# A decoder layer on one core: gate and up of FFN2, half 1, as seven products of 256 tokens

### What does this kernel compute?

```python
def swiglu(x, w_gate, w_up, w_down):
    return (jax.nn.silu(x @ w_gate) * (x @ w_up)) @ w_down
...
f = swiglu(rms_norm(x, ffn2_pre_g[l]), ffn2_w_gate[l], ffn2_w_up[l], ffn2_w_down[l])
x = x + 0.5 * rms_norm(f, ffn2_post_g[l])
```

### What was edited?

FFN2 of half 1 is written anew. The first five blocks (`C2`) are made as before, but their activations go to DRAM, as FFN1's do. The other 17 go through `strassen(1)`. It is the scheme above with the tokens of half 1 cut into two quarters of 256, so one product is 12 matmuls of 256 columns, over the same 128 x 512 weight blocks. DVE's additions and multiplications and ACT's copies out of the banks become 256 wide (`part2`). The split of the activation stays 512 wide and is done once a block instead of twice (`st_act_hi2`, `st_act_lo2`). The sums of activations are made by a new job (`combine2_job`), placed ahead of `norm(6)` while the first five blocks run, and POOL first joins hi and lo again for it (`whole2`, 16 additions of 128 x 256). Then one down product over all 22 blocks runs (`end_rows`). It keeps eight accumulators, the four `A` and the four `SB` banks, reads the activations back from DRAM in pairs of blocks, and closes the left 512 output columns two groups ahead of the right ones. The end reads these banks directly: `res_cz` and its additions are gone.

```diff
+C2 = 5
...
+END_PARTS = [("e", PAIRS, TT, "")]
+END_ORDER = [(j, ch) for j in range(PAIRS - 2) for ch in range(2)] + [(j, ch) for ch in range(2) for j in (PAIRS - 2, PAIRS - 1)]
...
-STAGES += list(ffn_stages(1, 1, 0, 4))
+STAGES += [("up110", up_parts(C2)), ("dn11", END_PARTS)]
...
+NS2 = N_FF - C2
+FIRST_T = (0, NST, NST + NS2)
...
+LAST_UP2 = START["up110"] + 2 * C2 - 1
+LAST = (LAST_UP, LAST_UP2)
+HELD = tuple(i + n for i in LAST for n in (1, 2))
...
+        combo2 = [(at(f"t{a}_hi", [P, TT, HT], HA + 8 * a * K, F32R), at(f"t{a}_lo", [P, TT, HT], HA + (8 * a + 4) * K, F32R))
+                  for a in range(4)]
+        whole2 = at("whole2", [P, TT, 4, HT], CZ)
+        summed2 = at("summed2", [P, 2, 4, HT], CZ + 24 * K)
+        part2 = at("part2", [P, 4, HT], HC + 24 * K)
...
+                k += 0 if i == 0 else TT
+                if ph:
+                    half = slice(HT * (i == 6), HT * (i == 6) + HT)
+                    return hb[0][:, k, half], hb[1][:, k, half]
                 op = hb if i == 6 else ha
-                k += 0 if i == 0 else TT
                 return op[0][:, k, :], op[1][:, k, :]
-            hi, lo = combo[{1: 0, 2: 1, 4: 2, 5: 3}[i]]
+            hi, lo = (combo, combo2)[ph][{1: 0, 2: 1, 4: 2, 5: 3}[i]]
             return hi[:, k, :], lo[:, k, :]
 
...
             dn(3)
-            for c in range(4):
-                up(1, c, 0, CH[c])
-                dn(c)
+            for j in range(C2):
+                up(1, 0, j, j + 1)
+                if j >= 3:
+                    up_store(2, j - 3, ACT2 + j - 3)
+            sp.wait_ge(w_lo_ok, LAST_UP2)
+            st_load(NST)
+            for j in range(C2 - 3, C2 - 1):
+                up_store(2, j, ACT2 + j)
+            sp.wait_ge(w_lo_ok, LAST_UP2 + 1)
+            sp.wait_ge(pe_done, DONE[LAST_UP2 - 2])
+            st_load(NST + 1)
+            up_store(2, C2 - 1, ACT2 + C2 - 1)
+            end_t = FIRST_T[2]
+            for tile in range(NST + 2, end_t):
+                sp.wait_ge(st_lo, 7 * (tile - 1))
+                st_load(tile)
+                st_store2(tile - 2)
+
+            def end_rows(j, ch):
+                load(rview, wrows(t["ffn2_w_down"], 2 * j * P, ch * TOK))
+
+            for slot in range(2):
+                sp.wait_ge(act_stored[slot], 16 * (N_FF + 2))
+            act_load(2, 0, None)
+            act_load(2, 1, None)
+            st_store2(end_t - 2)
+            sp.wait_ge(st_lo, 7 * end_t)
+            g0 = g[0]
+            end_rows(0, 0)
+            end_rows(0, 1)
+            st_store2(end_t - 1)
+            end_rows(1, 0)
+            for slot in range(2):
+                sp.wait_ge(act_stored[slot], 16 * (N_FF + N_FF // 2))
+            act_load(2, 2, None)
+            end_rows(1, 1)
+            for n, (j, ch) in enumerate(END_ORDER[4:]):
+                end_rows(j, ch)
+                if n % 2 == 0 and n // 2 + 3 < PAIRS:
+                    act_load(2, n // 2 + 3, g0 + 2 * (n // 2 - 1) + 1 if n >= 2 else None)
             assert g[0] == NG
 
 
...
+                    kk, half = k + TT * (a % 2), slice(HT * (a // 2), HT * (a // 2) + HT)
+                    pool.tensor_tensor(whole2[:, k, a, :], hb[0][:, kk, half].bitcast(F32), hb[1][:, kk, half].bitcast(F32),
+                                       ALU.add).then_inc(whole_ok, 1)
             for _ in norm(6, None):
                 pass
...
+            def strassen(ph):
 
                 for n in range(3):
-                    bank_free(BANK[LAST_UP] + 1 + n)
-                for q in range(NQ):
+                    bank_free(BANK[LAST[ph]] + 1 + n)
+                for q in range(7 * FIRST_T[ph], 7 * FIRST_T[ph + 1]):
...
                     pe.wait_ge(st_lo, q + 1)
-                    if q == 1:
-                        pe.wait_ge(combo_lo, 4 * TT)
-                    if i == 0 and tile >= 2:
+                    if i == 1 and nth == 0:
+                        pe.wait_ge(combo_lo, 4 * TT * (ph + 1))
+                    if i == 0 and nth >= 2:
                         pe.wait_ge(st_added, by_dve(tile - 2, "gate0"))
-                    elif i == 1 and tile:
+                    elif i == 1 and nth:
                         pe.wait_ge(st_copied, by_act(tile - 1, "gate1"))
                     elif i == 2:
...
+            def end_rows():
+
+                def rows_of(i, j, tt, out):
+                    ts = slice(tt * P, (tt + 1) * P)
+                    m = 3 * PAIRS + j
+                    hi, lo = rview(w_hi, i), rview(w_lo, i)
+                    for k in range(2):
+                        kk = 2 * j + k
+                        xh, xl = act_in[:, act_slot(m), k, 0, ts], act_in[:, act_slot(m), k, 1, ts]
+                        pe.matmul(out, xh, hi[:, k, :], start=(kk == 0), stop=False)
+                        pe.matmul(out, xl, hi[:, k, :], start=False, stop=False)
+                        last = pe.matmul(out, xh, lo[:, k, :], start=False, stop=(kk == 2 * PAIRS - 1))
+                    return last
+
+                for n, (j, ch) in enumerate(END_ORDER[:-2]):
+                    i = g[0]
+                    g[0] += 1
+                    m = 3 * PAIRS + j
+                    pe.wait_ge(w_lo_ok, i + 1)
+                    if ch == 0:
+                        pe.wait_ge(act_landed[m % 2], 32 * (m // 2 + 1))
+                    if n == 0:
+                        pe.wait_ge(st_added, by_dve(FIRST_T[2] - 1, "up0"))
+                        pe.wait_ge(st_copied, by_act(FIRST_T[2] - 1, "gate1"))
+                    for tt in range(TT):
+                        done = rows_of(i, j, tt, (SB[tt] if ch else A[tt])[:])
+                        if tt == TT - 1 or n == 2 * PAIRS - 3:
+                            done.then_inc(pe_done, 1)
+                i = g[0]
+                g[0] += 2
+                pe.wait_ge(w_lo_ok, i + 2)
+                for tt in range(TT):
...
+            def st_act_hi2(tile):
+
+                j = C2 + tile - NST
+                act.wait_ge(st_added, by_dve(tile, "prod1"))
+                act.wait_ge(act_stored[j % 2], 16 * (N_FF + j // 2))
+                act.activation(act_out[:, j % 2, 0, :], flat(part2[:, U2C:P5C + 1, :]), ACT.Copy).then_inc(act_hi_ok, 1)
...
+            def combine2_job():
+
+                yield from idle(COMBINE2_LEAD)
+                act.wait_ge(pe_done, DONE[START["dn103"] - 1])
+                for k in range(TT):
+                    yield
+                    yield
+                    act.wait_ge(summed_ok, 4 * (TT + k) + 4)
+                    for a in range(4):
+                        act.activation(combo2[a][0][:, k, :], summed2[:, k % 2, a, :], ACT.Copy).then_inc(combo_hi, 1)
...
+                j = C2 + tile - NST
+                dve.wait_ge(act_hi_ok, act2_of(tile))
+                dve.tensor_tensor(act_out[:, j % 2, 1, :], flat(part2[:, U2C:P5C + 1, :]), act_out[:, j % 2, 0, :].bitcast(F32),
+                                  ALU.subtract).then_inc(act_lo_ok, 1)
+
...
+                        if ph == 0:
+                            st_act_lo_of(tile - 1, 0)
                         st_prod_of(tile - 1, 1)
-                    elif i == 1 and tile:
-                        st_act_lo_of(tile - 1, 1)
+                    elif i == 1 and nth:
+                        if ph:
+                            st_act_lo2(tile - 1)
+                        else:
+                            st_act_lo_of(tile - 1, 1)
                     elif i == 4:
                         st_add(tile, P1C, 2, 4, "p1")
                     elif i == 5:
                         st_add(tile, P5C, 0, 5, "p5")
                     elif i == 6:
-                        if q == NQ - 1:
-                            dve.wait_ge(st_pe, NQ - 1)
-                            split(HELD[0], True)
+                        if q == q1 - 1:
+                            dve.wait_ge(st_pe, q1 - 1)
+                            split(LAST[ph] + 1, True)
                         st_add(tile, U2C, 1, 6, "u2")
-                    if 3 <= q + 3 < NQ:
+                    if q + 3 < q1:
                         st_split(q + 3)
-                    if q + 4 < NQ and (q + 4) % 7 in TURN_OF_T:
+                    if q + 4 < q1 and (q + 4) % 7 in TURN_OF_T:
                         st_sum(q + 4)
                     if i == 6:
                         st_prod_of(tile, 0)
-                dve.wait_ge(st_pe, NQ)
-                split(HELD[1], True)
-                st_act_lo_of(NST - 1, 0)
-                st_prod_of(NST - 1, 1)
-                st_act_lo_of(NST - 1, 1)
+                dve.wait_ge(st_pe, q1)
+                split(LAST[ph] + 2, True)
+                last = FIRST_T[ph + 1] - 1
+                if ph:
+                    st_prod_of(last, 1)
+                    st_act_lo2(last)
+                    return
+                st_act_lo_of(last, 0)
+                st_prod_of(last, 1)
+                st_act_lo_of(last, 1)
                 blk[0] += 2 * NST
 
...
```

(38 more changed lines are left out.)

241 lines of the change are left out of this document (142 added, 99 removed).

### What did one profiled run look like?

How to read it: one execution, slowest core, us unless ns; L and a number is a source line. 1 busy time by engine, 2 the same in 40 slices (tenths; PEclk the granted TensorE clock), 3 DMA queues, 4 the chain that set the end, 5 groups by cost and what they waited for, 6 DMA issues and landing times.

```text
span 2399.8 us, 34239 instructions
## 1 busy us (share of the span) xinstructions
PE 2358.5 (98%) x13608; PEld 1953.0 (81%) x13608; DVE 1313.8 (55%) x2240; ACT 1003.9 (42%) x1695; POOL 451.2 (19%) x611
## 2 busy tenths in 40 slices
PE   8999999999999999999999999999999999999997
PEld 7788888888877778888788777888888888888886
DVE  6766666534676554469655565455363546333334
ACT  7544444314343223455334443686254344222222
POOL 3020000062004333231212332431020112000001
PEclk9999999999999999999999999999999999999998
DMA  8433333684533459654253421764342444433331
GB/s 272 150 106 116 113 106 108 231 284 132 159 79 105 160 203 278 187 175 124 80 138 126 133 85 61 180 152 120 105 149 79 128 130 163 159 97 97 97 97 69
DMA packets 312735, 332.00 MB, mean 138 GB/s; under 512 B 15745, under 2 KB 237185, under 8 KB 312321
## 3 DMA queue, kind: packets, MB, share of 16 engines
q1 hardware_dynamic: 275680, 241.27, 32.2%
q0 software_dynamic: 35712, 88.28, 12.0%
q10 hardware_dynamic: 1184, 0.27, 0.1%
HBM read 273.07 MB, written 56.69 MB: 137 GB/s over the span
## 4 chain that ended last, share of the span: by engine, by line
PE 91%; DVE 3%; ACT 2%; issue 1%; POOL 1%; DMA 1%; SPq 0%; DVEq 0%; ACTq 0%; POOLq 0%
PE acc L1274 12%; PE acc L1276 12%; PE acc L1275 12%; PE acc L1303 7%; PE acc L1305 6%; PE acc L1304 6%; PE acc L1345 5%; PE acc L1347 5%; PE acc L1346 5%; PE side L1640 2%; PE acc L1397 2%; PE acc L1399 1%; PE acc L1398 1%; PE side L1698 1%; PE side L1455 1%
## 5 line engine op out<-in xcount | busy, mean ns | idle before, releaser
L2485 DVE TENSOR_TENSOR w_lo<-w_raw,w_hi 128x1024 fp32r<-128x1024 f32 x312 | 389.0, 1247 | 410.2 <-ACT w_hi L1875 406.4
L1875 ACT ACTIVATE w_hi<-w_raw 128x1024 fp32r<-128x1024 f32 x312 | 329.7, 1057 | 408.8 <-PE acc L1305 176.4
L1274 PE MATMUL acc<-ha_hi,w_hi 128*128 128x512 f32 x800 | 322.9, 404 | 0.0
L1276 PE MATMUL acc<-ha_hi,w_lo 128*128 128x512 f32 x800 | 313.5, 392 | 0.0
L1275 PE MATMUL acc<-ha_lo,w_hi 128*128 128x512 f32 x800 | 312.6, 391 | 0.0
L1274 PE MATMUL acc<-hb_hi,w_hi 128*128 128x512 f32 x480 | 187.1, 390 | 0.0
L1276 PE MATMUL acc<-hb_hi,w_lo 128*128 128x512 f32 x480 | 186.8, 389 | 0.0
L1275 PE MATMUL acc<-hb_lo,w_hi 128*128 128x512 f32 x480 | 186.7, 389 | 0.0
L1276 PEld LDWEIGHTS acc<-ha_hi,w_lo 128*128 128x128 f32 x800 | 150.4, 188 | 32.7
L1274 PEld LDWEIGHTS acc<-ha_hi,w_hi 128*128 128x128 f32 x800 | 150.6, 188 | 28.6
L1275 PEld LDWEIGHTS acc<-ha_lo,w_hi 128*128 128x128 f32 x800 | 150.8, 188 | 27.9
(11 more groups left out here) (491 smaller groups left out, 5100.5 us busy)
## 6 DMA issues: line engine op xcount, KB each, us to landing
w_raw<-in_ffn_w_down SPq DMA_DIRECT2D x88, 512.0 KB, 3.6
act_in<-act_dram SPq DMA_DIRECT2D x66, 512.0 KB, 5.3
w_raw<-in_w_in SPq DMA_DIRECT2D x56, 512.0 KB, 3.8
w_raw<-in_ffn_w_gate SPq DMA_DIRECT2D x52, 512.0 KB, 3.7
w_raw<-in_ffn_w_up SPq DMA_DIRECT2D x52, 512.0 KB, 3.8
act_dram<-act_out SPq DMA_DIRECT2D x44, 512.0 KB, 2.6
x_dram<-xbuf POOLq DMA_DIRECT2D x24, 512.0 KB, 3.3
xbuf<-x_dram POOLq DMA_DIRECT2D x24, 512.0 KB, 6.0
```

Of the source, the lines that this page charges most:

```text
L1274: pe.matmul(out, hi[:, k, 0:m], xh[:, k, 0:n], start=(k == 0), stop=False)
L1276: done = pe.matmul(out, lo[:, k, 0:m], xh[:, k, 0:n], start=False, stop=(k == KT - 1))
L1875: act.activation(w_hi[:, j % RING, :], w_raw[:, j % RING, :], ACT.Copy).then_inc(w_hi_ok, 1)
L2485: dve.tensor_tensor(w_lo[:, j % RING, :], w_raw[:, j % RING, :], w_hi[:, j % RING, :].bitcast(F32), ALU.subtract).then_inc(w_lo_ok, 1)
```

### What were the times without the change?

| | |
|---|---|
| runs | 2402.32, 2403.3 and 2404.18 us, median 2403.3 us |
| profiled execution | 2401.5 us, of which the span of the page is 2399.8 us and 1.7 us lie around it |
| mean granted TensorE clock | 0.997 |
| PE busy | 2358.5 us, 98% of the span |
| DVE and ACT busy | 1313.8 us and 1003.9 us |
| chain that ended last | 91% of it PE |
| FFN2 of half 1 | about 2025.0 to 2384.2 us of the span, 1056 matmuls of gate and up and 528 of down |

### What was expected?

PE bounds the old stretch; in the new products DVE's loop with its waits for ACT would. Products +3.7, idle +4.3, clock +2.35 and end -0.7 gave +9.65 us; forecast 2412.5 us, own range 2410 to 2415, stated range 2406 to 2416.

### What happened to the run time?

Run time stayed within half a per cent, up by 0.42%.

The changed kernel takes 2413.73 us (median of 4 runs, 2412.51 to 2415.11), the kernel before 2402.81 us beside it (4 runs, 2402.29 to 2404.18). The ratio is 1.0042, 95% interval 1.0029 to 1.0054: **slower by 0.4%**. The profiled execution took 2413.7 us, span 2411.8.

What follows compares the result with a forecast made beforehand.

Steps and rivals of the forecast that it cites:

- PE's step: In the products: a 256-column matmul takes 0.120 us on PE, so a block of seven products takes 10.08 us.
- DVE's loop: In the products: DVE's 8.89 us of work plus 2.18 us of waits make 11.07 us a block; +3.7 us with the edges.
- The idle at the end: Between the last product and the down product: PE idles 4.3 us because the first down tile is loaded late.
- What was costed at nothing: Down groups' loads and splits, and `combine2_job` and norm(6) in the first five blocks, are hidden under PE: 0 us.
- The clock: After the idle ahead of the down product, PE runs at half speed for 4.7 us: +2.35 us.
- The end of the kernel: At the kernel's end ACT squares the last bank itself, without DVE's addition first: -0.7 us.
- The sum: Whole kernel: 3.7 + 4.3 + 2.35 - 0.7 = +9.65 us.
- The clock stays up: Rival: the same, but no clock fall at the idle ahead of the down product; 2410.2 us, slower; chance 0.32.
- Slower than all this: Rival: late `st_raw` pairs or longer DVE differences make 11.5 us a block in the products; 2420 us; chance 0.03.
- Waits partly filled: Rival: DVE's waits in the products are partly filled, 10.7 to 10.8 us a block; about 2405 us; chance 0.10.
- PE sets the pace: Rival: the hi parts' lead absorbs the round trips, DVE's 8.89 us fit under PE's 10.08; 2392.4 us; chance 0.07.

Runs made afterwards that it cites:

- experiment 1: Changed kernel with all four of DVE's differences a block made one place earlier, before the lo part of the product ahead: 2394.24 us.
- experiment 2: Changed kernel plus one unused 512-wide DVE subtraction a block, placed in the wait between product 6's difference and its lo part: 2413.61 us.
- experiment 3: Changed kernel plus the same unused DVE subtraction a block, placed ahead of product 3's lo part, where DVE does not wait: 2424.31 us.
- experiment 8: Changed kernel with only product 6's difference made earlier, before product 5's lo part: 2398.82 us.
- experiment 4: Changed kernel with 8 blocks as before and 14 as products, first down tiles loaded a block earlier but behind a store in SP's queue: 2412.67 us.
- experiment 5: Changed kernel with 8 blocks as before and 14 as products, first down tiles loaded ahead of the activation store: 2408.34 us.
- experiment 6: Changed kernel with 8 and 14 blocks, first down tiles loaded ahead of the store, and all four differences made earlier: 2392.51 us.
- experiment 7: Changed kernel with 17 product blocks, differences made earlier, and 12 extra 512-column matmuls in PE's idle ahead of the down product: 2393.33 us.

### Why was the prediction right?

- *PE's step.* Predicted 0.120 us and 10.08 us a block. With the waits gone (experiment 1) a block is 2160.10 - 2150.02 = 10.08 us, between two of DVE's additions in the trace. Right. By the gap in the Trainium skill (TensorE: Matmul & The Clock Gate, Back-to-back issue gap) a block would have been 9.2 us, an estimate; the section gives that gap for single matmuls without the weight load that each matmul has here, and the trace does not agree with it: 0.120 us a matmul, not 0.109.
- *DVE's loop.* Predicted 8.89 us of work and 2.18 of waits, 11.07; measured 8.93 and 2.18, 11.11. Each of the five waits stands where it was put, within 0.05 us. Experiments 1 to 3 and 8 show that the waits, not the work, put DVE over PE. Products in all: 189.25 us against 188.6, **+4.35** instead of +3.7; the difference is 17 times 0.04. The first block takes 1.5 us more than the others (1.4 were given for the start) and the last one 1.06 less (1.0).
- *The idle at the end.* Predicted 4.3, measured **4.37** us; its cause is shown by experiments 4 and 5.
- *What was costed at nothing.* The first five blocks take 54.40 us, as before, although `combine2_job` was added there, and the down product has no wait of its own. Right.
- *The clock.* It fell, as said, but later than I had it. I took it to be low from PE's return for 4.7 us (+2.35); it was low from 0.9 us behind it for 3.4 us. The down product took 2396.62 - 2275.09 = 121.53 us. Measured in the same way it took 119.93 us in experiments 6 and 7, where the clock stayed up, so the fall cost **1.6** us. This is the term whose size was most off, and that it was not further off is partly luck: behind an idle of 4.5 us in experiment 3 the clock was low for 6.8 us, and the down product took 122.29. With it was wrong what I leaned on. That a 2.5 us idle leaves the clock up is so in some executions only, and the 4.7 us at the kernel's start are not fixed either: in the changed kernel's trace the step is short 3.3 us after PE's first work (13.28 - 9.95).
- *The end of the kernel.* Predicted -0.7. From PE's last matmul to the end 15.2 us instead of 15.6: **-0.4**. ACT starts 0.79 us sooner behind the last matmul, as said, and the last store is issued 0.9 us sooner; but from that issue to the end of the span pass 11.1 us instead of 10.6. The reason for this is open.
- *The sum.* 4.35 + 4.37 + 1.6 - 0.4 = 9.9 us, 10.9 by the medians, predicted 9.65. On the profiled execution's span the 2.06 us ahead of the stage come on top: 12.0, and it grew by 12.0. That the sum lies so near is luck in part: the products were put 0.65 us too low and the clock 0.75 too high.
- *The rivals.* "The clock stays up" did not occur: with an idle of 2.37 us or more ahead of the down product it fell in 7 profiles of 7, with 1.0 us or less in none of 4. "Slower than all this" did not occur either. "Waits partly filled" and "PE sets the pace" were false of this order of instructions, but the second is what one moved line makes of it: experiment 1's 2394.24 us against the 2392.4 given for that rival, which left out the fall of the clock. I gave it 0.07 for the kernel as written, and that was sound, since the order on DVE's queue is fixed. By the Trainium skill (TensorE: Matmul & The Clock Gate, Architectural detail, on queue depths) ACT and DVE take their queues strictly in order; the traces agree: DVE stood 0.70 us while the next instructions, an addition for one, had all they needed.

### What carries over to other kernels?

When work for a helper engine stays the same while the main engine's part shrinks, add up not only the helper's busy time but also each round trip that stands in its own queue; then look for an independent instruction that could stand between the two halves of the trip. Here each of four instructions a block moved one place earlier, and that turned a loss of 10.9 us into a gain of 9. Where one stage meets the next, go through every instruction ahead of the first load in the issuing queue: in experiment 4 a store placed there kept a tile waiting whose memory had been free for some ten microseconds.

### What did the runs show of the hardware?

At the same place of the same program the clock of TensorE falls in some executions and not in others. Behind the idle of 2.5 us at 109.5 it fell in 8 of the 13 profiles, behind that of 3.4 us at 776 in all 13 (the expectation of experiment 5 says "in some" of both). Even an idle of 1.3 us can be followed by a fall: behind the one at 1555 us, with another of 0.4 us 1 us later, it fell in 3 of 13 (experiments 3, 4 and 6), and the two such idles at 712 and 1418 us were never followed by one. From experiment 3, the idle and the window behind it:

```profile
1555.06 0.63 PE L1763 MATMUL side<-ident,arena 128*128 128x128 f32 x4 [1.31 <-ACT arena L2422]
...
1557.60:1560.90 3.30, 3.30 (x12) 2.64 (x11) 1.14 (x6) 1.82 (x7) 1.88 (x3) 0.50 1.00 181
```

Each time it fell it was low for 3 to 7 us, in some cases partly in the idle itself. Ahead of the down product a fall cost 1.5 to 2.8 us by that product's length. In 4 of the 7 profiles in which it fell there, it fell only after PE had gone back to work (at 2276.0 here, 0.9 us after). The Trainium skill (TensorE: Matmul & The Clock Gate, The HAM clock gate) says of the rise at a kernel's start that it comes at different places from run to run; the start of these profiles agrees (4.7 us after PE's first work before the change, 3.3 us after it), and the falls vary in the same way.

Runs of one kernel differ by 2 to 7 us here, and a single profile can be off by as much: FFN2 of half 1 begins between 2025.0 and 2031.3 us in the 13 profiles, though the work ahead of it is the same in all of them. In the latest, experiment 4's, some 4 of the 6.3 us lie at the three falls of the clock and 2 at the load at 950 us. Compare both traces ahead of the changed stage before you charge a difference to the change.
